# Two output-projection pieces of 512 columns a tile in place of four of 256, inside the even layer's attention

## The edit

The class that holds the hosted projection takes pieces of 512 columns, two a tile, instead of 256 columns, four a tile. In the attention passes the pieces are placed in steps 0 and 6, instead of steps 1, 4, 6 and 8. The last tile's projection in the sample stage follows from the same constant: its loop of two pieces ahead of the sample's transposes now covers the whole tile, and the loop behind them is empty.

```
 class MixedRows:
-    WIDE = 256
+    WIDE = 512
     PARTS = D // WIDE
...
-        BESIDE = {1: 0, 4: 1, 6: 2, 8: 3}
+        BESIDE = {0: 0, 6: 1}
```

## The program it belongs to

```
def even_mixer_prompt(h, w_in, w_out, ...):
    q, kv, qi, ki, wi, bg, cg, xin = even_project(h, w_in, q_norm, k_norm)
    ...
    # per block of 128 queries: indexer scores, top 256 keys of each query,
    # softmax attention of 8 heads over the kept keys
    o_a = from_blocks(lax.map(block, ...))
    y_b, conv_state = short_conv(cg * xin, zero_buf, conv_w, conv_b)
    out = jnp.concatenate([o_a, bg * y_b], axis=-1) @ w_out
    return out, kv, ki, conv_state
# every sub-layer: x += gate(c) * f(...)
```

## Where the time went without the edit

| what | before |
|---|---|
| median time, us | 4847.59 |
| profiled execution, us | 4850.46 |
| its span, us | 4848.9 |
| TensorE busy | 3625.0 us (75%) |
| VectorE busy | 1770.4 us (37%) |
| ScalarE busy | 897.4 us (19%) |
| GpSimd busy | 611.5 us (13%) |
| hosted products L983, `side_ps` | 448, from 563.1 to 1090.2 us |
| the last tile's, `mixed_ps` | 64, from 1106.7 to 1126.8 us |

### Profiler output for the unedited kernel

How to read it: one execution, slowest core, us unless ns; L and a number is a source line. 1 busy time by engine, 2 the same in 40 slices (tenths; PEclk the granted TensorE clock), 3 DMA queues, 4 the chain that set the end, 5 groups by cost and what they waited for, 6 DMA issues and landing times. The chain is left out here.

```text
span 4848.9 us, 47822 instructions
## 1 busy us (share of the span) xinstructions
PE 3625.0 (75%) x15367; PEld 2193.7 (45%) x15368; DVE 1770.4 (37%) x3940; ACT 897.4 (19%) x1658; POOL 611.5 (13%) x821
## 2 busy tenths in 40 slices
PE   5998578786149999399789998045778558499995
PEld 2343345563024444244368886044566423244442
DVE  3000588962641111500066664425545321411113
ACT  1000222221020000200033331113444210200001
POOL 0000432223000000100011110122211110000001
PEclk8999577887569999699988997575888768699997
DMA  6664211003167871312200000230000131575563
GB/s 229 237 204 138 83 45 46 34 25 105 43 250 268 290 248 46 126 66 81 73 31 31 31 16 2 67 92 24 18 18 2 46 101 40 196 267 205 183 213 137
DMA packets 223574, 528.35 MB, mean 109 GB/s; under 512 B 30801, under 2 KB 87977, under 8 KB 216460
## 3 DMA queue, kind: packets, MB, share of 16 engines
q1 hardware_dynamic: 197008, 443.70, 26.5%
q0 software_dynamic: 16768, 52.57, 3.2%
q10 hardware_dynamic: 9600, 29.58, 1.6%
HBM read 452.84 MB, written 85.06 MB: 111 GB/s over the span
## 5 line engine op out<-in xcount | busy, mean ns | idle before, releaser
L822 PE MATMUL z_ps<-w_cols,featT 128*128 128x438 f32 (+1 forms) x1664 | 636.4, 539 | 3.6 <-PEq L114 3.6
L822 PEld LDWEIGHTS z_ps<-w_cols,featT 128*128 128x128 f32 x1664 | 313.4, 191 | 330.7 <-issue 330.7
L2524 PE MATMUL g_ps<-wg,xT 128*128 x736 | 328.6, 600 | 1.7 <-ACT xT L2553 0.8
L2541 PE MATMUL y_ps<-wd,hT 128*128 x736 | 326.8, 597 | 1.3
L2524 PE MATMUL u_ps<-wu,xT 128*128 x736 | 323.4, 592 | 0.0
L849 DVE COPY z_cols<-z_ps 128x438 f32<-128x438 f32 (+1 forms) x52 | 32.1, 617 | 659.1 <-PE z_ps L822 547.7
L2581 DVE TENSOR_TENSOR hid<-sg,u_ps 128x512 f32<-128x512 f32 x46 | 31.6, 687 | 609.2 <-PE u_ps L2524 609.2
L1145 ACT ACTIVATE lg<-lg,nmax 128x128 f32<-128x128 f32 (+7 forms) x192 | 143.7, 748 | 553.6 <-DVE nmax L1130 553.5
L2524 PEld LDWEIGHTS g_ps<-wg,xT 128*128 128x128 f32 x736 | 141.6, 193 | 180.7 <-issue 180.7
L2524 PEld LDWEIGHTS u_ps<-wu,xT 128*128 128x128 f32 x736 | 139.8, 190 | 176.0 <-issue 176.0
L1130 DVE CUSTOM_DVE_ANT_0 lg<-lg_ps,biased 128x128 f32<-128x128 f32 (+7 forms) x192 | 139.0, 724 | 207.1 <-PE lg_ps L1104 170.5
(11 more groups left out here) (752 smaller groups left out, 5863.6 us busy)
## 6 DMA issues: line engine op xcount, KB each, us to landing
wg<-in_w_expert_gate SPq DMA_DIRECT2D x32, 2048.0 KB, 8.2
wu<-in_w_expert_up SPq DMA_DIRECT2D x32, 2048.0 KB, 9.6
wd<-in_w_expert_down SPq DMA_DIRECT2D x32, 2048.0 KB, 9.7
w_ada_later<-in_w_ada SPq DMA_DIRECT2D x40, 1024.0 KB, 5.3
y_slots<-y_rows ACTq DMA_DIRECT2D x46, 512.0 KB, 8.0
cx<-z_even SPq DMA_DIRECT2D x24, 512.0 KB, 4.6
w_cols<-in_o_w_in SPq DMA_DIRECT2D x12, 886.0 KB, 6.7
z_odd<-z_cols SPq DMA_DIRECT2D x48, 221.5 KB
```

Of the source, the lines that this page charges most:

```text
L822: last = pe.matmul(acc[q % 4][:, 0:n], featT[:, k, m * P:(m + 1) * P], w[i % 2][:, k, 0:n], start=(k == 0), stop=(k == KC - 1))
L2524: last = pe.matmul(ps[:, :], xT[:, j, :], wt[:, ring, j, :].rearrange("p one f -> p (one f)"), start=(j == 0), stop=(j == KC - 1))
L2541: last = pe.matmul(y_ps[:, cols], hT[:, f, :], X.down[:, ring, f, cols] .rearrange("p one f -> p (one f)"), start=(f == 0), stop=(f == FC ...
```

## Expected

VectorE was taken to limit passes two to seven and TensorE the last pass. 4847.6 - 8 (last pass) - 3 (sample stage) + 16 (six passes) gave about 4852 us, range 4836 to 4864.

## Timing with the edit

New time over old: 1.0056, so slower.

The changed kernel takes 4873.20 us (median of 5 runs, 4866.67 to 4878.28), against 4847.59 us before: the ratio is 1.0056 with a 95% interval from 1.0041 to 1.0070 (a ratio here goes by all runs and is not exactly the quotient of the two medians). The profiled execution took 4871.96 us, its span is 4870.4 us, and TensorE was busy for 3635.3 us in it, VectorE for 1771.1 us. Both engines have about the work that they had (3625.0 and 1770.4 us), so the time was lost in waits.

What follows compares the result with a forecast made beforehand.

Steps and rivals of the forecast that it cites:

- the piece in step 6 makes VectorE wait about 4 us in place of 0.65 us a pass: Passes two to seven: a piece 3.6 us longer ahead of the next head's logits turns a 0.65 us wait into about 4.
- the pass gets a part of this back: Passes two to seven: step 4 loses its piece, leaving a net loss of 2.5 to 3 us each, about 16 us.
- The credit: Passes two to seven: the gain from step 4 losing its piece and short wait, set against step 6's longer wait.
- the piece in step 0 is hidden but for the first pass: Passes two to seven: the step 0 piece hides behind VectorE's end of the top-256 search, except in the first of them.
- the last pass gains 8 us: Last pass: the step 0 piece lies mostly in TensorE's 7.02 us wait for the first softmax; about 8 us saved.
- its own terms, 17 to 19 less 10.7: Last pass: 17 to 19 us of pieces exposed before, 3 + 7.7 us left exposed after.
- the sample stage gains 3 us: Sample stage: the last piece of 3.62 us no longer starts behind the transposes; about 3 us saved.
- a tile saves about 1 us of TensorE time by wide pieces: Each tile: a 512 piece takes an estimated 7.7 us, just under twice a 256 piece, saving about 1 us of TensorE.
- The way in which it could have ended faster: Middle passes: if steps 4 and 6 already waited several us each, near zero loss, about 4836 us; chance of faster 0.2.

## Review

### Why the prediction was wrong

The forecast was 4852 us, no measurable change leaning slower; measured are 4873.20 us, slower by 25.6 us (ratio 1.0056, 1.0041 to 1.0070).

In what follows a pass is the attention of one tile of 128 queries, and VectorE's step k of it runs from its masking of head k to the next. A wait "ahead of step 7" is VectorE's wait for the logits of head 7, which TensorE makes in its own step 7, behind a piece placed in step 6. Sums of waits are over passes two to seven, of one profiled execution.

The main cause is the length of the piece in step 6. In these passes VectorE's step is the tightest thing in the loop (6.8 us for step 6 of pass seven without its wait), and TensorE works through its stream in order. A piece of 512 columns with its residual holds TensorE for 7.78 us, one of 256 for 3.94 us (1001.41 to 1005.35), and the next head's logits stand behind it. VectorE's waits for the logits of head 7 went from 5.0 to 28.3 us over the six passes, 23.3 of the 37.5 us that these passes lost. With the piece moved to step 8 those waits were 0, and with pieces of 256 columns in steps 0, 4, 6 and 8 they were 9.7 us. Moving it away did not make the kernel faster, though (1.0055): in step 8 it delays the last head's values and the last indexer scores, and the tails of the passes, from the masking of the eighth head on, grew by 25.4 us. In both places that were run the long piece costs, since something that VectorE needs soon stands behind it.

The second cause is TensorE's clock. In passes two to six the changed kernel leaves TensorE idle for 2.4 to 4.1 us right ahead of its value products of steps 3 and 5, where the kernel before left 0 to 0.7 us, and these steps then run at a granted clock of about 0.50, 1.2 GHz. In pass six step 3 takes 10.56 us at 0.52, against 6.90 us at 1.00 before; that pass has the largest difference, and in passes two, five and seven step 3 was at 0.50 before the change too. The waits ahead of steps 4 to 6 went from 12.3 to 21.0 us. Repeating useless transposes in exactly that gap brought the waits ahead of steps 4 and 6 of the changed kernel from 21.0 to 4.5 us, and its ratio from 1.0056 to 1.0035, with intervals that overlap. With four short pieces, the first in step 0, the same filling brought 1.0025 to 0.9995, with intervals that do not. Filling one or two steps earlier left step 3 at 0.50 in passes two to six. The Trainium skill, TensorE: Matmul & The Clock Gate, section "HAM oscillation — how this bites in real kernels", says that long gaps in which TensorE is idle between bursts send its clock back to half rate, so that the next burst starts cold; the trace of pass six agrees, with 2.79 us for the value products behind 3.05 us of idleness against 1.45 us without. That page's example has transfers as what TensorE waits for; here it is VectorE.

Point by point:

- That the piece in step 6 makes VectorE wait about 4 us in place of 0.65 us a pass: right. Measured are 3.92 to 6.10 us a pass, 4.48 us in pass seven.
- That the pass gets a part of this back, since step 4 loses its piece "with a like short wait", for a net loss of 2.5 to 3 us a pass and about 16 us in all: this is the step that failed. The waits behind the piece of step 4 did go (6.8 us ahead of step 5, now 0), but 6.6 us more came ahead of step 4 and 8.9 us more ahead of step 6. These two are put down to the clock, as the filling took most of them away. The credit had the wrong sign, and the six passes lost 37.5 us. The forecast took TensorE's speed in the steps without a piece as given, while the placement of the pieces sets it.
- That the piece in step 0 is hidden but for the first pass: right as a wait ahead of step 1 (3.8 us in pass two, none in the others), but it missed what the move out of step 1 does. Moving one piece of 256 columns from step 1 to step 0 alone cost 0.25% (ratio 1.0012 to 1.0038), as it moved TensorE's idle time from ahead of the key transposes to ahead of its value products in step 3.
- That the last pass gains 8 us: too much (its own terms, 17 to 19 less 10.7, give 6 to 8). From its first to its eighth masking it gained 3.8 us (41.5 to 37.7 us). Its tail lost 1.6 us (14.5 to 16.1 us from the eighth masking to the last transposes), though the piece of step 8, 3.9 us long, was no longer in it: the last two groups of value products took 3.52 and 3.65 us for 1.90 and 1.89 us, and the clock over the tail was 0.63 for 1.00.
- That the sample stage gains 3 us: right. From its first piece to the next block's first work it took 34.8 us after, 38.0 us before.
- That a tile saves about 1 us of TensorE time by wide pieces: too much. A 512 piece takes 7.78 us and two of 256 take 7.88 us, so a tile saves 0.2 us. Half as many weight loads made next to no difference.
- The way in which it could have ended faster, one long wait for two that were several us each already, failed: the short waits were 1.1 us a pass ahead of step 5 and 0.8 us ahead of step 7.

At the point where the projected rows are loaded back the changed kernel is 27.5 us behind (1224.61 us before, 1252.07 us after): 37.5 us lost in the six passes, 2.9 and 3.1 us gained in the last pass and the sample stage, and 4.0 us gained outside of these stretches, 2.9 of them ahead of pass two. The rest of the profiled execution, whose code is the same, was 6 us shorter; no cause is claimed for that, as the five runs of the changed kernel lie up to 12 us apart and others of one kernel up to 21 us.

### What to carry to other kernels

Work that is hosted in another engine's loop has to be shorter than the room at the place where it stands. In step 6 of pass seven that room was about 3.3 us, an estimate: the piece of 3.94 us overran it by the wait of 0.65 us, and the piece of 7.78 us by 4.48 us. Halving the number of pieces doubles the block and saved next to nothing here (7.78 us against 7.88 us). Read the block from the timeline, piece by piece, at the clock that those rows show. Before taking such work out of a step, look at where TensorE's idle time moves: a gap right ahead of its tightest group can cost more than the work did, and a gap elsewhere may cost nothing.

### What the hardware showed that was not expected

- Useless work made the kernel faster. With 18 to 22 transposes more in one step of each of five passes, a kernel at 1.0025 came to 0.9995 of the time before.
- The position of the filling mattered more than its amount. 28 to 30 transposes more in step 1 left step 3 at a clock of 0.50 in passes two to six; 18 to 22 right ahead of the slow group raised it to 0.64 to 1.00.
- A gap of a few microseconds was enough to do harm: in pass six the value products took 2.79 us behind 3.05 us of idleness, 1.52 us behind 0.88 us and 1.52 us behind 1.34 us. But no length of the gap divides the two cases: with transposes repeated in steps 2 and 4, value products of step 5 ran at 0.14 us each behind 2.81 us of idleness in pass three and at 0.24 us each behind 2.23 us in pass five. Something besides the length of the gap matters; what it is, no run here separates.
